# Reordering the first normalisations of a two-layer trunk on eight cores

**Trace summary.** How to read it: one execution, slowest core, us unless ns; L and a number is a source line. 1 busy time by engine, 2 the same in 40 slices (tenths; PEclk the granted TensorE clock), 3 DMA queues, 4 the chain that set the end, 5 groups by cost and what they waited for, 6 DMA issues and landing times.

```text
span 1733.9 us, 28344 instructions; the slowest of 8 cores (1729.4 to 1733.9 us)
## 1 busy us (share of the span) xinstructions
PE 1677.8 (97%) x8476; PEld 787.7 (45%) x8476; DVE 1092.9 (63%) x1947; ACT 575.0 (33%) x1034; POOL 639.9 (37%) x816
## 2 busy tenths in 40 slices
PE   4898999999999999999999999999999999999998
PEld 2444455544444444444444444444454444444443
DVE  3545577577666656576666666666766655555558
ACT  3355777321412303322222222223342132130333
POOL 4313567500000000267677677677882000000002
PEclk9899999999999999999999999999999999999999
DMA  8722013142313202243214224214215222131004
GB/s 234 122 37 40 13 23 50 30 76 36 56 25 67 49 17 45 45 72 59 40 29 85 41 28 86 40 27 80 35 24 101 38 39 46 37 50 25 13 1 195
DMA packets 67282, 93.49 MB, mean 54 GB/s; under 512 B 46400, under 2 KB 46656, under 8 KB 67136
## 3 DMA queue, kind: packets, MB, share of 16 engines
q0 software_dynamic: 16704, 60.82, 20.8%
q1 hardware_dynamic: 50144, 30.76, 7.2%
q10 hardware_dynamic: 288, 0.10, 0.0%
HBM read 133.60 MB, written 8.39 MB: 82 GB/s over the span
## 4 chain that ended last, share of the span: by engine, by line
PE 90%; DVE 3%; issue 2%; DMA 1%; POOL 1%; ACT 1%; DVEq 0%; POOLq 0%; ACTq 0%; SPq 0%
PE pm L715 57%; PE pm L725 27%; PE pm L940 1%; PE pm L935 1%; PE pm L720 1%; DMA h<-x 1%; DVE h L1114 1%; PE pm L931 1%; DVE arena L1424 0%; POOL xn L1471 0%; DMA wring<-wtiles 0%; PE pm L922 0%; DVE pm L1316 0%; POOL nst L1449 0%; ACT junk L976 0%
## 5 line engine op out<-in xcount | busy, mean ns | idle before, releaser
L715 PE MATMUL pm<-wring,arena 128*128 128x512 bf16 x2176 | 499.2, 380 | 3.4 <-ACT arena L1004 3.2
L1114 DVE TENSOR_TENSOR h<-pm,h 128x512 f32<-128x512 f32 x416 | 285.1, 689 | 196.7 <-PE pm L715 195.6
L715 PE MATMUL pm<-hnT,wring 128*128 128x512 bf16 (+1 forms) x1408 | 325.7, 385 | 6.5 <-ACT arena L1004 2.7
L715 PEld LDWEIGHTS pm<-wring,arena 128*128 128x128 bf16 x2176 | 212.3, 98 | 256.9 <-issue 6.8
L1440 POOL DMA_DIRECT2D wring<-wtiles x116 | 64.4, 561 | 644.7 <-PE pm L725 357.5
L715 PE MATMUL pm<-wring,hnT 128*128 128x512 bf16 x1280 | 299.6, 379 | 0.0
L725 PE MATMUL pm<-hnT,wring 128*128 128x512 f16 x960 | 235.9, 379 | 3.6 <-DVE pm L1316 1.3
L715 PEld LDWEIGHTS pm<-hnT,wring 128*128 128x128 bf16 (+1 forms) x1408 | 138.1, 99 | 171.8 <-issue 16.6
L715 PEld LDWEIGHTS pm<-wring,hnT 128*128 128x128 bf16 x1280 | 122.0, 98 | 132.8
L1316 DVE TENSOR_TENSOR pm<-pm,arena 128x512 f32<-128x512 f32 x80 | 55.9, 699 | 152.6 <-PE pm L725 152.6
L725 PEld LDWEIGHTS pm<-hnT,wring 128*128 128x128 f16 x960 | 93.1, 98 | 119.4 <-issue 9.6
(11 more groups left out here) (131 smaller groups left out, 1976.5 us busy)
## 6 DMA issues: line engine op xcount, KB each, us to landing
wring<-wtiles POOLq DMA_DIRECT2D x116, 512.0 KB, 7.3
h<-x SPq DMA_DIRECT2D x16, 512.0 KB, 12.5
out<-arena SPq DMA_DIRECT2D x16, 512.0 KB, 2.7
arena<-arena SPq DMA_TRANSPOSE x80, 2.4
xn<-positions SPq DMA_DIRECT2D x4, 256.0 KB, 3.3
arena<-ret_norm_w SPq DMA_DIRECT2D x4, 256.0 KB, 7.2
wring<-norm_final_w SPq DMA_DIRECT2D x1, 512.0 KB, 3.4
smask<-c_smask SPq DMA_DIRECT2D x1, 256.0 KB, 18.3
```

Source lines behind the costliest of these rows:

```text
L715: mm = eng.matmul(out, lhsT=lhs[i], rhs=rhs[i], start=i == 0, stop=i == n - 1)
L1114: bk.release(eng.tensor_tensor(out=hs, in0=bk.of(*use)[:, :], in1=hs, op=ALU.add), *use)
```

**Old kernel.**

| | us |
|---|---|
| time, median of 3 (1736.24 to 1736.68) | 1736.25 |
| the profiled execution's own time | 1735.4 |
| its span, slowest core (cores 1729.4 to 1733.9) | 1733.9 |
| TensorE matmul busy | 1677.8 (97%) |
| VectorE busy | 1092.9 (63%) |
| GpSimd busy | 639.9 (37%) |
| ScalarE busy | 575.0 (33%) |
| TensorE's share of the chain that ended last | 90% |

**Computes.**

```python
# x: (8, 2048, 1024) float32; D_MODEL 1024, SEQ 2048
def rmsnorm(x, w):
    y = x * lax.rsqrt(jnp.mean(x * x, axis=-1, keepdims=True) + EPS)
    return y * w

def short_conv_mixer(a, b, c, w_conv):
    u = c * a
    up = jnp.pad(u, ((0, 0), (2, 0), (0, 0)))
    y = up[:, 0:S] * w_conv[0]
    for k in range(1, 3):
        y = y + up[:, k:k + S] * w_conv[k]
    return b * y

h = x
for layer in range(2):
    hn = rmsnorm(h, norm_mix_w[layer])
    if layer == 0:
        a, b, c, q, f, i, g = split(hn @ even_w_in, ...)   # a, b, c: 512 columns each
        y_conv = short_conv_mixer(a, b, c, conv_w)
        y_rec = hgrn2_mixer(q, f, i, g, ...)
        mix = concat(y_conv, y_rec) @ even_w_out
    else:
        ...                                                # retention, out projection
    h = h + mix
    hn = rmsnorm(h, norm_ffn_w[layer])
    gate, up = split(hn @ ffn_w_in[layer])
    h = h + (silu(gate) * up) @ ffn_w_out[layer]
return rmsnorm(h, norm_final_w)
```

**Change tried.** The order of the first norm's steps is written out by hand, tile by tile. The first four roots and three weight loads alternate on GpSimd, where three weight loads stood ahead of the first root. Scaled tiles are made by VectorE (tiles 0, 1, 4, 6), ScalarE (2, 3 and every odd one from 5 on) and GpSimd (8, 10, 12, 14); before, tiles 0 to 3 were VectorE's and the rest GpSimd's. Flips of a token group stand behind earlier conv units. Units 0 and 1 share their projections another way: a and c of both in unit 0, b of both in unit 1. A small activation runs at the start on ScalarE. Tiles 4 and 5 of x are issued when the square of tile 3 is done, 6 and 7 behind the landing of the first weight tile, 8 to 11 behind the second, 12 to 15 behind the third. The step "bounds" moves from unit 3 to unit 6.

```diff
+    def scaled(*tiles):
+        for t in tiles:
+            yield ("ms", EV, t)
+            yield ("scale", EV, t)
+            if t >= 8:
+                yield ("load", 1 if t < T - 1 else 2)
+
+    def flips(*tiles):
+        for t in tiles:
+            yield ("flip", EV, t)
+
+    def first_norms():
+        for t in range(TPG):
+            yield ("ms", EV, t)
+        for t in range(TPG):
+            yield ("scale", EV, t)
+            if t != 2:
+                yield ("load", 1)
+            if t > 0:
+                yield from flips(t - 1)
+        yield from flips(TPG - 1)
+        yield from scaled(4)
+
+    def norms_behind(u):
+        if u == 0:
+            yield from scaled(5)
+            yield from flips(4)
+            yield from scaled(6)
+            yield from flips(5)
+        elif u == 1:
+            yield from scaled(7)
+            yield from flips(6, 7)
+            yield from scaled(8, 9, 10)
+        elif u == 2:
+            yield from flips(8)
+            yield from scaled(11)
+            yield from flips(9, 10, 11)
+            yield from scaled(12)
+        elif u == 3:
+            yield from scaled(13)
+            yield from flips(12, 13)
+            yield from scaled(14, 15)
+        elif u == 4:
+            yield from flips(14, 15)
...
-    yield from np0.upto(TPG - 1)
+    yield from first_norms()
     for u in range(NU):
-        g = u % 8 // 2
-        if 2 <= u < 6:
-            yield from norm_step()
-            yield from norm_step()
...
         yield ("conv", u)
-        if u == 3:
+        yield from norms_behind(u)
+        if u == 6:
             yield ("bounds",)
-        if u < 2:
-            for _ in range(2 * u + 1):
-                yield from norm_step()
...
+    def xn_by(p, t):
+        if p != EV:
+            return "pool"
+        if t < TPG:
+            return "dve" if t < 2 else "act"
+        return "act" if t % 2 else "dve" if t < 8 else "pool"
...
                 for nm in "acb":
                     w = w_cols((nm, cp))
-                    for v in {0: (0, 1), 1: ()}.get(u, (u,)):
+                    for v in (((0, 1), ())[(nm == "b") != (u == 1)] if u < 2 else (u,)):
...
+        act.wait_ge(half_ok, half_ok.at())
+        early = mean_sq, mean_sq.mark(eng.activation(out=junk[:, 0:1], in_=nst[:, 62:63], func=AF.Square, scale=1.0), "early")
...
+            elif s[0] == "scale" and xn_by(s[1], s[2]) == "act":
+                _, p, t = s
+                act.wait_ge(root_ok, root_ok.at(t))
+                if t >= NXN:
+                    act.wait_ge(*bk.filled("flip", p, t - NXN))
+                xn_act.mark(eng.activation(out=xn[t % NXN][:], in_=h[:, t, :], func=AF.Copy, scale=nst[:, 32 + t:33 + t]), t)
...
-        pool.wait_ge(x_in[1], 16)
-        issued = load_weights(issued, 3)
...
             if t == TPG:
-                sp.wait_ge(*w_at(("a", 0)))
+                sp.wait_ge(mean_sq, mean_sq.at(EV, TPG - 1))
+            elif t in (6, 8, 12):
+                sp.wait_ge(*w_at(({6: "a", 8: "c", 12: "b"}[t], 0)))
             x_in[t].mark(eng.dma_start(out=h[:, t, :], in_=xv[:, t, :]), by=16)
```

More of the change, by code:

```diff
@@ L226, in program_steps @@
 def program_steps():
-    np0, npf, np1, npg = Norm(EV, 0, 1), Norm(F0), Norm(RT), Norm(F1)
+    npf, np1, npg = Norm(F0), Norm(RT), Norm(F1)
     count = {"gate_up": 0, "rope": 0}
@@ L616, in emit @@
     u_edge, tc_ok, lg_ok, edge_ok, ex_ok, exp_ok = (sig(n) for n in ("u_edge", "tc_ok", "lg_ok", "edge_ok", "ex_ok", "exp_ok"))
-    root_ok, xn_dve = sig("root_ok"), sig("xn_dve")
+    root_ok, xn_dve, xn_act = sig("root_ok"), sig("xn_dve"), sig("xn_act")
     lb_dve, lb_act = sig("lb_dve"), sig("lb_act")
@@ L680, in h_ready @@
         return bk.freed(*{F0: ("mix_out", t, 1), RT: ("down", 0, 3, t, 1), F1: ("ret_out", NT - T + t, 1), FIN: ("down", 1, 3, t, 1)}[p])
+    def xn_by(p, t):
[4 more added lines that the diff above has]
+        return "act" if t % 2 else "dve" if t < 8 else "pool"
     def xn_ready(p, t):
-        return (xn_dve, xn_dve.at(t)) if p == EV and t < TPG else (xn_ok, xn_ok.at(p, t))
+        return {"dve": (xn_dve, xn_dve.at(t)), "act": (xn_act, xn_act.at(t)), "pool": (xn_ok, xn_ok.at(p, t))}[xn_by(p, t)]
     def unit(u):
@@ L965, in last_tap @@
             tc_ok.mark(eng.activation(out=tcv[u % 2], in_=ub[ci][g % 2][:, 2:2 + GS], func=AF.Copy, scale=tap), u)
-        junk_last = (mean_sq, 0)
+        junk_last = early
         sgt_last = [None, None]
@@ L1148, in vector_program @@
                 bk.release(to, "flip", p, t)
-            elif s[0] == "scale" and s[1] == EV and s[2] < TPG:
+            elif s[0] == "scale" and xn_by(s[1], s[2]) == "dve":
                 _, p, t = s
@@ L1458, in pool_program @@
                 issued = load_weights(issued, len(wlist))
-            elif s[0] == "scale" and s[1] == EV and s[2] < TPG:
+            elif s[0] == "scale" and xn_by(s[1], s[2]) != "pool":
                 root_ok.mark(root(EV, s[2]), s[2])
```

**After the run.** Change in run time: -0.28%.

| | before | changed |
|---|---|---|
| time, median of 7 (us) | 1735.99 | 1730.55 |
| profiled execution (us) | 1735.4 | 1730.1 |
| its span, slowest core (us) | 1733.9 | 1728.6 |
| first projection starts (us) | 21.66 | 18.93 |
| unit 5 starts (us) | 74.05 | 68.16 |

The ratio is 0.9972, interval [0.9961, 0.9982]: faster by 5.4 us, where 13.5 were forecast.

What follows compares the result with a forecast made beforehand. TensorE was taken to bound the kernel, starving until the first eight convolution units are done. The sum was 1736.25 - 3.2 (earlier start) - 11 (holes and slow clock) = about 1722; predicted 1722.5 us, range 1718.5 to 1729.5.

Steps and rivals of the forecast that it cites:

- The start: First projection: table load ahead of the first x tile, first root not behind three weight issues; 18.4 us, 3.2 us earlier.
- The carry to the end: Behind 84.5 us TensorE is full to 140 us and idles only 25 us in the remaining 1594; the shift should reach the end.
- the share of the idle time and of the slow clock that would go: TensorE's early stretch: two thirds of 13.1 us of holes and 3.4 us of slow clock go, about 11 us.
- The hole before the third unit: Seventh and eighth tile wait on ScalarE behind the first unit's evacuation; a 2 to 3 us hole and cold start stay.
- The x tiles: Tiles from the fifth on, sent for only when the first weight tile has landed, wait 9.35 us and come late.
- The way to no gain that was named: x tiles compete with weight tiles, in-order engines hold evacuations; 14 us of new holes leave 1736 us; same 0.04, slower 0.03.

Runs made afterwards that it cites:

- the new start alone: Kernel before, with only the first four tiles as changed (early table load, roots between weight loads, tiles 2 and 3 scaled by ScalarE): 1743.8 us, ratio 1.0024.

**Why the prediction was wrong.**

The forecast was 1722.5 us, from 1718.5 to 1729.5; measured were 1730.55 us against 1735.99 before, ratio 0.9972 [0.9961, 0.9982]. The direction and the mechanism of the start were right, the size was not. Times are of the slowest core where nothing else is said, and units and tiles are counted from 0.

The start: the first projection was put at 18.4 us, 3.2 us earlier. It came at 18.93 us in the changed kernel, 2.7 us earlier. This step held on the slowest core, with the table load (1.28 us) and the weight issues off the path of the first root. It is less on the others: by the medians of the eight cores the first projection moved from 20.5 to 19.1 us. On the table load the trace agrees with the Trainium skill, "ScalarE: Activation LUTs", section "What ACT_TABLE_LOAD costs", which gives about 1283 ns for the load itself.

The carry to the end: since TensorE is full behind the first convolution units, the shift was expected to reach the end. Unit 5, the sixth of the 16, starts 5.9 us earlier (68.16 against 74.05) and the kernel ends 5.4 us earlier. This held on the slowest core, and in the variants: with the scalings from tile 4 on back on GpSimd unit 5 starts 6.5 us earlier still and the time falls by 7.0. It did not hold on every core. From unit 5 to the end takes 1659.7 to 1660.1 us on the cores of before; in the changed kernel 1660.1 to 1660.4 on three cores, and 1661.6 to 1663.1 on the five on which unit 5, behind its wait of 2.65 us, starts slow (granted clock 0.51 to 0.88 from 64 to 68 us, where the three read 1.00).

The step that failed is the share of the idle time and of the slow clock that would go: "Of the 13.1 us of holes and 3.4 us of slow clock I expect two thirds to go, about 11 us." From the first projection to unit 5 TensorE took 52.4 us before and 49.2 after, 3.2 us less. Its waits there are 13.2 us before (12.1 for tiles scaled by GpSimd, 1.1 for a PSUM bank) and 11.6 after (5.1 for tiles scaled by ScalarE, 3.0 for VectorE's last step on a tile, 2.5 for a PSUM bank, 0.8 and 0.2). As many projections run slow as before; of the rest of the 3.2 us, 1.2 are transposes of a tile ("flips") that took 1.01 us in place of 0.61, four before and one after. By the medians of the eight cores the stretch took 51.3 and 46.2 us, 5.1 less, with waits of 12.5 and 9.5: still less than half of the 11 us. The prediction counted what GpSimd gains when others scale, and not what the others pay. The squares of all tiles are ScalarE's, their roots GpSimd's. A scaling put on ScalarE directly behind its own square waits for a trip to GpSimd and back, the work that GpSimd has still in its queue included, and everything after it in ScalarE's program order waits along.

**The main cause of the outcome** is that the reordering brought much and the sharing of the scalings took over half of it back. ScalarE stood 12.3 us in six waits for GpSimd's root between 18 and 70 us, and as long on every core. With the same scalings on the same engines, and only the next squares put ahead of each wait, that wait fell to 3.7 us and the kernel took 1724.6 us. With all scalings from tile 4 on given back to GpSimd it took 1723.6 us, 12.4 under the 1736.0 of before and 7.0 under the changed kernel (11.6 and 6.1 if each is held against the runs of before beside it). So the order without the sharing lands within 1.1 us of where the forecast had put the whole change (1722.5), which counted on the sharing as well: that is chance. The Trainium skill, "Trainium Architecture — The Big Picture", section "Inside one NeuronCore", says that each engine has an instruction stream of its own and that they synchronise through semaphores only. The trace agrees: ScalarE's scaling of tile 15 waited 2.84 us for GpSimd's root, and the next piece of ScalarE's stream, the last tap of the convolution's unit 3, ran only behind it, at 64.66 us.

Of the 12.4 us, 2.7 to 3.0 are the earlier start on the slowest core, of which 1.8 were left at unit 5 when it was made alone (1.8 and 1.3 by the medians of the cores). The rest comes from the order of squares, flips, the side step "bounds", the x tiles and units 0 and 1; the runs do not part these. One piece can be read in the trace of before: at unit 3 ScalarE waited 2.54 us for VectorE's small operand of "bounds", then loaded a table for 1.28 us with the squares of tiles 13 and 14 behind it, and TensorE waited 4.6 us for the next scaled tile:

```profile
59.80 1.28 ACT L996 ACT_TABLE_LOAD   x1 [2.54 <-DVE small L1172]
61.09 0.20 ACT L996 ACTIVATE small<-small 128x4 f32<-128x4 f32 x1
61.20 1.04 ACT L976 ACTIVATE junk<-h 128x1024 bf16<-128x1024 f32 x1
...
64.89 1.01 PE L720 MATMUL pm<-ident,xn 128*128 128x128 bf16 x8 [4.61 <-POOL xn L1471]
```

That hole is in the kernel with the new start alone as well (4.62 us), and in none where "bounds" had moved. It was not tried by itself.

The hole before the third unit: 2 to 3 us were forecast, with a cold start. It was 3.0 us, but on the slowest core the 24 matmuls behind it ran at full rate (5.12 us for the 23 recorded). The cold starts came elsewhere there: in unit 1 behind a hole of 2.9 us before the flip of tile 5, which the prediction lacked, and in unit 3 (7.44 us for 5.34). On six of the other seven cores this step held: behind holes of 3.0 to 3.4 us the third unit took 6.6 to 7.8 us. The prediction also gave the seventh tile's scaling to ScalarE, while the change gives it to VectorE.

The x tiles: their late arrival was named as a cause of before. With all of them from the fifth on sent behind the first weight tile, as before the change, the changed kernel took 1729.9 us, so in it the new order of transfers brought nothing. In the kernel with the late scalings on GpSimd, sending the fifth and sixth at once traded a 3.1 us hole for 2.1 us of waiting for a weight and a longer hole before unit 2, for 1722.9 against 1723.6 us.

The way to no gain that was named (engines that work in order hold PSUM evacuations behind a tile that has not landed) had the right form and for the most part the wrong thing waited for: it was the root. By the chain of waits a landing is behind one hole only, the 2.9 us before the flip of tile 5: ScalarE squared that tile at 27.08 us, when it had landed, and root, scaling and flip followed. Being named, the way should have weighed in the sum. That the time still fell, as the chance of 0.93 had it, is owed to the start and the order.

**What to carry to other kernels.**

Before work is moved to an idle engine, write down what that engine does just before it and who makes the operand: a busy share of 33% says nothing when the moved step waits for a round trip through another engine in the middle of an in-order queue. If it must go there, put the producer's next pieces ahead of the wait; that alone was worth 5.9 of 1730.5 us here. Time the parts of a compound change apart: here one part paid 12.4 us and another took 7.0 back. And read more cores than the slowest: which unit ran slow differed from core to core, the wait for the root did not.

**What the runs showed of the hardware.**

- One scaling of 128 x 1024 (f32 to bf16) takes 0.75 us on VectorE, 1.15 on ScalarE and 1.12 on GpSimd. GpSimd's power of one column takes 0.55 us, at times 1.05.
- A hole and its clock are not tied one to one. Behind the same wait of 3.0 us before unit 2 of the changed kernel the 24 matmuls took 5.34 us on core 0 (wait 2.96) and 7.72 us on core 1 (3.00), so a part of them ran at 1.2 GHz there. With all late scalings on GpSimd, waits of 1.58 and 1.59 us were followed by 5.34 us on core 2 and 8.26 us on core 4. Short waits in a row, 0.8 and 2.2 us around transposes, were followed by a slow unit 3 on core 4 of the changed kernel (7.44 us, granted clock 0.50 in its first 2.8 us), and 0.6 and 2.2 us by one at full rate on core 0 (5.34 us).
- In the first 28 us the clock column reads 1.00 although the first eight matmuls start 0.43 us apart and later ones 0.22: there the spacing tells the clock, the column does not.
- Weight tiles that the queue converts from f32 to bf16 fill the 16 engines at some 150 to 170 GB/s (1.00 busy at 168 GB/s from 60 to 74 us in the changed kernel), x tiles at up to 350 (1.00 busy at 352 GB/s from 28 to 34 us before). By these two rates a tile of 512 KB takes all engines about 3.1 us as a weight tile and 1.5 us as an x tile (an estimate).
